# Decoder layer on one core: the second block of x is loaded and transposed earlier

## The chip, the cores and the metric

The kernel runs on one core of a Trainium2 chip. The metric is the device time of one execution in microseconds (us). Weights and activations lie in HBM and are brought into the on-chip memory by DMA. TensorE (PE) multiplies matrices, VectorE (DVE) and ScalarE (ACT) do the elementwise work, GpSimd (POOL) a few small jobs, and SyncE (SP) issues most loads.

## The reference

One layer of a decoder for 256 tokens of width 1024, in float32, with 16 heads of 64:

```python
y = rmsnorm(h, norm_mix)            # h = x, (1, 256, 1024)
q, k, v = split(y @ w_in, 3)        # w_in (1024, 3072)
s = q @ k.T * dh ** -0.5 + rel_bias[rel_bucket(dist)]     # causal, per head
h = h + softmax(s) @ v @ w_out
h = h + square(relu(rmsnorm(h, norm_mlp) @ mlp_up)) @ mlp_down
return rmsnorm(h, final_norm)
```

With 256 tokens there is one block of attention, so every query sees all keys at or before its own place. The root mean square norm divides each token's row by a factor of its own and multiplies each of the 1024 columns by a gain.

## The kernel before

The 256 tokens are two blocks of 128 (`tb` = 0, 1), and the 1024 columns are eight slices of 128 (`k` = 0 to 7). A product needs its operand with the columns on the partitions, so x is turned slice by slice on TensorE against a unit matrix (`transposes_first`, L326). VectorE takes the turned slices out of their banks and multiplies them by the gain of each column into `yF` (`yT_whole`, L1039). The factor of each token is found beside this: ScalarE squares and sums the rows (L811, L814, L819) and takes a root (L732), VectorE takes the reciprocal (`root_inverse`, L1020). TensorE spreads this factor over the partitions with one product against the unit matrix (`spread_factor`, L336), and VectorE multiplies `yF` by it (`yT_scaled`, L1031). The result is split into a high and a low part, since most products of the kernel run in three passes over such parts; ScalarE makes the high part, and GpSimd (block 0) or VectorE (block 1, L1045) the low part.

The first weight tile, 256 columns of v, is used whole and unsplit (`v_first`, L372). It is the product of `yF` before the per-token factor, which ScalarE puts on afterwards. Each slice k is one product, which the profile shows as two matmul instructions. This tile comes in four pieces of 256 KB, two slices each, with a semaphore of their own (`v_piece` and, for the last, `raw_full[0]`). The other weight tiles are 1 MB each, and go through four slots.

SyncE issues the loads in a fixed order: x's first block in two halves of 256 KB (L228), the first two v pieces (L233), x's second block whole, 512 KB (L231), the other two v pieces (L233), then the first q tile in two halves (L235, L236), and then the tiles in turn (L222). The load of the fifth tile goes into slot 0 again, so it waits for both first v units.

TensorE's order in the head is written out: a few products on constants while nothing has landed (L603), the transposes of block 0 with the turning of the gains (L321) among them, `v_first(0)`, `v_first(1)`, then the first q tile (L411, L417). Inside `v_first(0)` stand, ahead of slice 3, the spread of block 0's factor and, ahead of slice 4, the eight transposes of block 1. `v_first(1)` begins with the spread of block 1's factor.

Banks: block 0's slices are turned into banks 4, 4, 6, 6, 5, 5, 5, 5 and block 1's into 6, 6, 6, 6, 7, 7, 7, 7 (`FIRST`). So block 1's transposes may only begin when VectorE has taken slices 2 and 3 of block 0 out of bank 6, which is what `yf_done` at 2 says. VectorE's order in the head is: weight block 0 (slices 0 to 1, 2 to 3, 4 to 7), reciprocal 0, scale block 0 in two halves, weight slices 0 to 3 of block 1, reciprocal 1, weight slices 4 to 7 of block 1, scale block 1 in two halves, and the two low parts of block 1.

Of the kernel before, what the change touches and what calls it, by code (L numbers as in the profile page):

```python
# [87 lines left out]
def build(nc, x, rel_bias, norm_mix, norm_mlp, mlp_up, mlp_down, w_in, w_out, final_norm,  # L88
# [9 lines left out]
    with ExitStack() as ctx:  # L98
# [3 lines left out]
        def sem(name):  # L102
            return ctx.enter_context(nc.semaphore(name))
# [70 lines left out]
        q_first, fill_made, yf_done = sem("q_first"), sem("fill_made"), sem("yf_done")  # L174
# [22 lines left out]
        def cols(slot_tensor, slot):  # L197
            return slot_tensor[:, slot, :].rearrange("p (k n) -> p k n", k=KB)
# [16 lines left out]
        @block.sync  # L215
        def _(sp):
            def load(slot, src, split):

                if split is not None:
                    sp.wait_ge(lo_done, split)  # L220
                n = CE // src.shape[1]
                nc.sync.dma_start(raw[:, slot, :].rearrange("p (k n) -> p k n", n=n), src  # L222
                                  ).then_inc(raw_full[slot], 16)


            for b in range(2):
                own = slice(b * 512, (b + 1) * 512)
                nc.sync.dma_start(h_sb[:, 0, own], x_rows[0][:, own]).then_inc(x_half[b], 16)  # L228
            for i in range(PIECES):
                if i == 2:  # L230
                    nc.sync.dma_start(h_sb[:, 1, :], x_rows[1]).then_inc(x_next, 16)  # L231
                ks = slice(i * KB // PIECES, (i + 1) * KB // PIECES)
                nc.sync.dma_start(cols(raw, 0)[:, ks, :], w_in_v[:, ks, 2 * D:2 * D + CW]  # L233
                                  ).then_inc(v_piece[i] if i < PIECES - 1 else raw_full[0], 16)
            nc.sync.dma_start(cols(raw, 1)[:, 0:4, :], w_in_v[:, 0:4, 0:CW]).then_inc(q_first, 16)  # L235
            nc.sync.dma_start(cols(raw, 1)[:, 4:8, :], w_in_v[:, 4:8, 0:CW]).then_inc(raw_full[1], 16)  # L236
            for t, (c, part) in enumerate(IN_PARTS):
                if t > WHOLE:
                    own = slice(PART_BASE[part] + c * CW, PART_BASE[part] + (c + 1) * CW)
                    if t == SLOTS:  # L240
                        sp.wait_ge(unit_done, TB)
                    load(t % SLOTS, w_in_v[:, :, own], 2 * (t - SLOTS - WHOLE) + 2 if t > SLOTS else None)
            for q in range(CHUNKS_OUT):
                load(q, w_out_v[:, 2 * q:2 * q + 2, :], 2 * (OUT0 + q - SLOTS - WHOLE) + 2)
            with sp.Fori(0, CHUNKS_UP // 2) as i:
                for r in range(2):
                    load(2 * r, up_v[:, :, bass.ds(i * 2 * CW + r * CW, CW)], 8 * i + SPLIT0 - 6 + 4 * r)
                    load(2 * r + 1, down_v[:, bass.ds(i * 4 + 2 * r, 2), :], 8 * i + SPLIT0 - 4 + 4 * r)
            for tb in range(TB):
                def quarters(rows_of):  # L250
                    return rows_of.rearrange("p (a n) -> p a n", a=4)[:, 0:4:3, :]

                for b in range(2):
                    sp.wait_ge(left_ready, 2 * tb + b + 1)
                    sp.wait_ge(right_ready, 2 * tb + b + 1)
                    if b == 0:
                        nc.sync.dma_start(out_rows[tb][:, 256:768], y_sb[:, tb, 256:768]).then_inc(stored, 16)
                    else:
                        nc.sync.dma_start(quarters(out_rows[tb]), quarters(y_sb[:, tb, :])).then_inc(stored, 16)
            sp.wait_ge(stored, 16 * 2 * TB)  # L260
            sp.wait_ge(bias_stored, 16)
# [51 lines left out]
        def _(pe):  # L313
            mm = nc.tensor.matmul

            def transposes_first(tb):

                for k in range(KB):
                    if tb == 0 and k == 4:
                        pe.wait_ge(mix_loaded, 16)  # L320
                        nc.tensor.transpose(bank[MIX][:, 0:KB], mix_rows[:], ident[0:KB, 0:KB]).then_inc(mix_turned, 1)  # L321
                    if tb == 0 and k % 4 == 0:
                        pe.wait_ge(x_half[k // 4], 16)
                    if tb == 1 and k == 0:
                        pe.wait_ge(x_next, 16)
                    last = nc.tensor.transpose(bank[FIRST[tb][k]][:, k % 4 * P:(k % 4 + 1) * P],  # L326
                                               h_sb[:, tb, k * P:(k + 1) * P], ident[:])
                    if k in ((1, 3, 7) if tb == 0 else (3, 7)):
                        last.then_inc(yt_done, 1)

            def spread_factor(tb):

                pe.wait_ge(rstd_done, tb + 1)
                per_row = stat[:, tb, RSTD:RSTD + 1]
                same = bass.AP(tensor=per_row.tensor, offset=per_row.offset, ap=[per_row.ap[0], [0, P]])
                mm(bank[SPREAD[tb]][:, 0:P], same, ident[:], start=True, stop=True).then_inc(spread_done, 1)  # L336
# [19 lines left out]
            def v_first(tb):  # L356

                acc = bank[UNIT[tb]][:, 0:CW]
                wf = cols(raw, 0)
                for k in range(KB):  # L360
                    if k == 3 and tb == 0:
                        spread_factor(0)
                    if k == 4 and tb == 0:
                        transposes_first(1)
                    if k == 0 and tb == 1:
                        spread_factor(1)
                    if k in ((0, 2, 4) if tb == 0 else (0, 4)):
                        pe.wait_ge(yf_done, k // 2 + 1 if tb == 0 else k // 4 + 4)
                    if tb == 0 and k % (KB // PIECES) == 0:
                        i = k // (KB // PIECES)  # L370
                        pe.wait_ge(v_piece[i] if i < PIECES - 1 else raw_full[0], 16)
                    last = mm(acc, yF[:, k, tb * P:(tb + 1) * P], wf[:, k, :], start=(k == 0), stop=(k == KB - 1))  # L372
                last.then_inc(unit_done, 1)
# [234 lines left out]
            pe.wait_ge(ident_made, 1)  # L608
            transposes_first(0)
            v_first(0)  # L610
            v_first(1)

            first_tile("q")
# [677 lines left out]
```

## Time and profile before

| | us |
|---|---|
| median of 3 runs | 300.0 |
| the three runs | 299.81, 300.0, 300.75 |
| the profiled execution | 301.47 |
| its span in the trace | 299.6 |
| TensorE busy in that span | 292.3 |
| VectorE busy | 199.7 |
| ScalarE busy | 164.4 |

The profile is of one execution. Its span runs from the first to the last instruction in the trace, and the execution's own time has a little more around it. Times in the trace count from the start of the span. "Busy" is the time in which an engine has at least one instruction in work. A row with "x8" groups eight instructions.

### The profile page before, as it was taken

To read this page: it belongs to the slowest core of one execution; us is meant where nothing else is said; L and a number is where in the kernel's file an instruction comes from. 1 tells how busy PE (TensorE), PEld (TensorE's weight loads), DVE (VectorE), ACT (ScalarE), POOL (GpSimd) and SP (SyncE) were. 2 spreads that over 40 slices of the span, in tenths; PEclk is the share of its full clock that TensorE was granted. 3 is DMA by queue.
4 is the path that set the end of the run, shared out by engine and by line. 5 is a ranking of instruction groups with operands and counts; after the bars stand their busy time and mean duration, and the time that the engine had idled before them with its cause. 6 is when DMAs were issued, how large, how long until landed. Compare 5 with 4: busy or idle time off the path is not lost.

```text
span 299.6 us, 4480 instructions
## 1 busy us (share of the span) xinstructions
PE 292.3 (98%) x1597; PEld 249.4 (83%) x1597; DVE 199.7 (67%) x379; ACT 164.4 (55%) x297; POOL 15.5 (5%) x33
## 2 busy tenths in 40 slices
PE   8999999999999999999999999999999999999992
PEld 6788898888888888888888888888888888888882
DVE  2687768797887458896666567467467467467542
ACT  4694656763875537766356355355354454444443
POOL 0317401100000000000000000000000000000000
PEclk9999999999999999999999999999999999999999
DMA  6999997558206370688547457557556555620003
GB/s 214 354 331 332 318 309 258 184 201 286 98 1 202 110 251 3 210 280 258 164 157 261 142 165 255 144 182 235 149 195 216 166 198 196 192 88 2 0 14 126
DMA packets 36844, 55.77 MB, mean 186 GB/s; under 512 B 1096, under 2 KB 30304, under 8 KB 36832
## 3 DMA queue, kind: packets, MB, share of 16 engines
q1 hardware_dynamic: 35888, 52.43, 54.3%
q0 software_dynamic: 928, 3.17, 3.5%
q8 instruction: 8, 0.13, 0.2%
q14 instruction: 4, 0.03, 0.0%
q10 hardware_dynamic: 16, 0.00, 0.0%
HBM read 54.53 MB, written 1.07 MB: 186 GB/s over the span
## 4 chain that ended last, share of the span: by engine, by line
PE 96%; DMA 2%; ACT 0%; SPq 0%; issue 0%; ACTq 0%; DVE 0%
PE bank L507 37%; PE bank L425 26%; PE bank L432 13%; PE bank L411 2%; PE bank L372 2%; DMA raw<-in_a_w_in_dram 2%; PE bank L478 2%; PE bank L449 1%; PE bank L417 1%; PE bank L495 1%; PE bank L569 1%; PE bank L451 1%; PE bank L450 1%; PE bank L467 1%; PE bank L465 1%; PE bank L386 1%
## 5 line engine op out<-in xcount | busy, mean ns | idle before, releaser
L951 DVE TENSOR_TENSOR w_lo<-raw,w_hi 128x1024 fp32r<-128x1024 f32 x94 | 113.0, 1222 | 43.0 <-ACT w_hi L687 41.8
L687 ACT CAST w_hi<-raw 128x1024 fp32r<-128x1024 f32 x93 | 95.4, 1049 | 34.1 <-PE bank L507 32.9
L425 PE MATMUL bank<-yT,w_hi 128*128 128x512 f32 x336 | 81.4, 391 | 0.0
L425 PEld LDWEIGHTS bank<-yT,w_hi 128*128 128x128 f32 x336 | 62.2, 188 | 12.8 <-DVE w_lo L951 0.3
L507 PE MATMUL bank<-w_hi,hT 128*128 128x512 f32 x256 | 71.8, 390 | 0.0
L507 PEld LDWEIGHTS bank<-w_hi,hT 128*128 128x128 f32 x256 | 47.1, 188 | 9.0
L432 PEld LDWEIGHTS bank<-yT,w_lo 128*128 128x128 f32 x336 | 44.0, 191 | 2.2
L432 PE MATMUL bank<-yT,w_lo 128*128 128x256 f32 x336 | 44.7, 283 | 0.0
L507 PE MATMUL bank<-w_lo,hT 128*128 128x512 f32 x128 | 40.2, 390 | 0.0
L791 ACT COPY part<-bank 128x256 f32<-128x256 f32 x32 | 11.8, 370 | 35.4 <-PE bank L432 34.3
L507 PEld LDWEIGHTS bank<-w_lo,hT 128*128 128x128 f32 x128 | 24.0, 188 | 5.2
L1119 DVE TENSOR_TENSOR z_sb<-bank,part 128x256 f32<-128x256 f32 x32 | 13.5, 420 | 21.4 <-ACT part L791 21.4
L795 ACT CAST hT<-s_sb 128x256 fp32r<-128x256 f32 x32 | 13.0, 407 | 13.8 <-DVE s_sb L1121 13.8
L507 PE MATMUL bank<-w_hi,oT 128*128 128x512 f32 x64 | 19.6, 398 | 0.0
L774 ACT ACTIVATE probs<-probs,negmax 128x128 f32<-128x128 f32 (+1 forms) x32 | 14.2, 445 | 5.2 <-DVE negmax L1072 5.0
L1121 DVE SCALAR_TENSOR_TENSOR s_sb<-z_sb 128x256 f32<-128x256 f32 x32 | 13.6, 425 | 1.1
L1126 DVE TENSOR_TENSOR hT<-s_sb,hT 128x256 fp32r<-128x256 f32 x32 | 13.3, 418 | 1.0 <-ACT hT L795 1.0
L507 PEld LDWEIGHTS bank<-w_hi,oT 128*128 128x128 f32 x64 | 11.8, 188 | 2.5 <-issue 0.2
L766 ACT ACTIVATE part<-bank 128x256 f32<-128x256 f32 x16 | 6.1, 380 | 11.7 <-PE bank L432 9.7
L507 PE MATMUL bank<-w_lo,oT 128*128 128x512 f32 x32 | 11.0, 390 | 0.0
L1072 DVE CUSTOM_DVE_ANT_0 probs<-bank,bias_sb 128x128 f32<-128x128 f32 (+1 forms) x32 | 9.8, 347 | 0.2 <-PE bank L467 0.2
L372 PE MATMUL bank<-raw,probs 128*128 128x256 f32 x32 | 7.9, 385 | 1.2 <-DMA raw<-in_a_w_in_dram 1.0
(108 smaller groups left out, 254.3 us busy)
## 6 DMA issues: line engine op xcount, KB each, us to landing
raw<-in_mlp_up_dram SPq DMA_DIRECT2D x16, 1024.0 KB, 5.5
raw<-in_mlp_down_dram SPq DMA_DIRECT2D x16, 1024.0 KB, 4.8
raw<-in_a_w_in_dram SPq DMA_DIRECT2D x10, 1024.0 KB, 8.4
raw<-in_a_w_out_dram SPq DMA_DIRECT2D x4, 1024.0 KB, 4.8
bias_sb<-bias_by_distance POOLq DMA_DIRECT2D x4, 512.0 KB, 4.9
raw<-in_a_w_in_dram SPq DMA_DIRECT2D x4, 256.0 KB, 6.4
raw<-in_a_w_in_dram SPq DMA_DIRECT2D x2, 512.0 KB, 8.6
out_dram<-y_sb SPq DMA_DIRECT2D x4, 256.0 KB, 2.2
```

The costliest lines, as they stand in the source:

```text
L372: last = mm(acc, yF[:, k, tb * P:(tb + 1) * P], wf[:, k, :], start=(k == 0), stop=(k == KB - 1))
L425: mm(dst[:], wh[:, k, i * P:(i + 1) * P], yT[:, k, :, :], start=(k == 0), stop=False, skip_group_check=True)
L432: last = mm(dst[:, 0:T], wl[:, k, i * P:(i + 1) * P], yT[:, k, HI, :], start=False, stop=(k == KB - 1), skip_group_check=True)
L507: last = mm(bank[ACC[tb][c]][:], lhs(l), w[:, r, c * 512:(c + 1) * 512], start=first, stop=(stop and l == LO), skip_group_check=True)
L687: nc.scalar.copy(w_hi[:, slot, part_of], raw[:, slot, part_of]).then_inc(hi_done, 1)
L774: last = nc.scalar.activation(probs[:, j, own], probs[:, j, own], ACT.Exp, bias=negmax[:, j, tb:tb + 1], scale=-1.0, accum_out=rowsum[:, j ...
L791: nc.scalar.copy(part[:, i, :], bank[UP[i]][:, T:2 * T]).then_inc(upart_done, 1)
L795: nc.scalar.copy(hT[:, par, i, HI, :], s_sb[:, i, :]).then_inc(hhi_done, 1)
L951: v.tensor_tensor(w_lo[:, slot, own], raw[:, slot, own], f32(w_hi[:, slot, own]), ALU.subtract).then_inc(lo_done, 1)
L1119: v.tensor_tensor(z_sb[:, i, :], bank[UP[i]][:, 0:T], part[:, i, :], ALU.add).then_inc(z_done, 1)
L1121: v.scalar_tensor_tensor(s_sb[:, i, :], z_sb[:, i, :], 0.0, z_sb[:, i, :], ALU.max, ALU.mult).then_inc(s_done, 1)
L1126: v.tensor_tensor(hT[:, par, i, LO, :], s_sb[:, i, :], f32(hT[:, par, i, HI, :]), ALU.subtract).then_inc(hT_ready, 1)
```

## The change

Two places are touched. On SyncE's queue the load of x's second block moves from behind the second v piece to behind the first one. In `v_first(0)` the eight transposes of block 1 move from ahead of slice 4 to ahead of slice 2, with an explicit wait for `yf_done` at 2 in front of them. Since the spread of block 0's factor stands ahead of slice 3, it now comes behind the transposes, and before it came ahead of them. VectorE's, ScalarE's and GpSimd's orders are as they were.

```diff
             for i in range(PIECES):
-                if i == 2:
+                if i == 1:
                     nc.sync.dma_start(h_sb[:, 1, :], x_rows[1]).then_inc(x_next, 16)
                 ks = slice(i * KB // PIECES, (i + 1) * KB // PIECES)
                 nc.sync.dma_start(cols(raw, 0)[:, ks, :], w_in_v[:, ks, 2 * D:2 * D + CW]
...
                 for k in range(KB):
                     if k == 3 and tb == 0:
                         spread_factor(0)
-                    if k == 4 and tb == 0:
+                    if k == 2 and tb == 0:
+                        pe.wait_ge(yf_done, 2)
                         transposes_first(1)
                     if k == 0 and tb == 1:
                         spread_factor(1)
```

## Rows read from the trace of the kernel before

**Rows 1.** The page: busy us of each engine, share of the span, instructions

```profile
PE 292.3 (98%) x1597; PEld 249.4 (83%) x1597; DVE 199.7 (67%) x379; ACT 164.4 (55%) x297; POOL 15.5 (5%) x33
```

**Rows 2.** Stretch, its length, busy us (instructions) by engine, PEclk, DMA share, GB/s

```profile
8.20:294.40 286.20, 286.13 (x1576) 244.77 (x1576) 196.47 (x367) 159.44 (x286) 14.83 (x27) 1.00 0.58 187
```

**Rows 3.** The chain of waits, in order of time: start us, us, what

```profile
2.22 5.83 DMA raw<-in_a_w_in_dram
...
8.19 0.67 PE bank L372 x2
8.86 0.22 PE bank L336 x2
9.08 0.43 PE bank L372 x2
9.52 1.06 PE bank L326 x8
10.58 1.73 PE bank L372 x8
12.31 0.22 PE bank L336 x2
...
15.98 3.67 PE bank L411 x16
...
32.72 1.84 PE bank L425 x8
```

**Rows 4.** DMA issues, KB, us to landing: p0, then xn

```profile
raw<-in_a_w_in_dram SPq DMA_DIRECT2D x1, 256.0 KB, 4.1
...
h_sb<-in_x_dram SPq DMA_DIRECT2D x1, 512.0 KB, 6.7
```

**Rows 5.** Timeline of SyncE's queue: start us, us, engine, line, operation

```profile
1.75 0.94 SPq L233 DMA_DIRECT2D raw<-in_a_w_in_dram  x2
2.73 0.47 SPq L231 DMA_DIRECT2D h_sb<-in_x_dram  x1
```

**Rows 6.** By stretches, the head; columns as in rows 2

```profile
0.00:4.00 4.00, 3.14 (x9) 2.63 (x10) 0.28 (x2) 1.80 (x2) 0.65 (x6) 1.00 0.45 144
4.00:5.00 1.00, 1.00 (x6) 0.67 (x4) 0.00 (x0) 0.39 (x3) 0.00 (x0) 1.00 0.89 236
5.00:6.00 1.00, 0.86 (x6) 0.60 (x5) 0.65 (x4) 0.83 (x3) 0.00 (x0) 1.00 1.01 273
6.00:7.00 1.00, 0.97 (x4) 0.68 (x4) 0.97 (x3) 0.00 (x0) 0.00 (x0) 1.00 0.93 351
7.00:8.00 1.00, 0.16 (x1) 0.00 (x0) 0.00 (x0) 0.00 (x0) 0.00 (x0) 1.00 0.99 327
```

**Rows 7.** Timeline: k0 and k1, VectorE's passes, weight load of spread 1

```profile
6.03 1.13 PE L372 MATMUL bank<-raw,probs 128*128 128x256 f32 x4 [0.17 <-DVE probs L1039]
...
9.12 1.29 DVE L1031 TENSOR_TENSOR y_sb<-probs,bank 128x512 f32<-128x512 f32 x2 [2.15 <-PE bank L336]
...
11.02 0.16 DVE L1020 RECIPROCAL stat<-stat 128x1 f32<-128x1 f32 x1
...
11.93 0.41 PEld L336 LDWEIGHTS bank<-ident,stat 128*128 128x128 f32 x2
```

**Rows 8.** Timeline behind spread 1, and slot 0's load with its landing

```profile
14.04 1.29 DVE L1045 TENSOR_TENSOR yT<-y_sb,yT 128x512 fp32r<-128x512 f32 x2 [0.20 <-ACT yT L739]
...
16.01 0.37 SPq L222 DMA_DIRECT2D raw<-in_a_w_in_dram  x1
...
raw<-in_a_w_in_dram SPq DMA_DIRECT2D x1, 1024.0 KB, 7.3
```

**Rows 9.** Timeline: constant products, weight loads of block 0's eight transposes

```profile
0.86 3.33 PE L603 MATMUL bank<-const-float32-1.0 128*128 128x256 f32 x8 [0.86 <-PEq L1282]
...
3.77 0.87 PEld L326 LDWEIGHTS bank<-ident,h_sb 128*128 128x128 f32 x4
...
5.17 0.45 PEld L326 LDWEIGHTS bank<-ident,h_sb 128*128 128x128 f32 x4
```

## Prediction

> **What bounds the kernel now.** I read four views, in this order. First the page's engine line: TensorE is busy 292.3 us of a 299.6 us span [rows 1]. That alone says little, so second the busy time by stretches: from 8.2 to 294.4 us TensorE has 286.13 us of work in 286.20 us [rows 2]. There is no hole after 8.2 us that could swallow a delay or hide a gain. Whatever TensorE does earlier or later at the head moves the end by the same amount, and only the order of the head counts. Third, the chain of waits shows the one wait in the head that the chain passes through: a load of 5.83 us ends at 2.22 + 5.83 = 8.05 us, and TensorE's next product starts at 8.19 [rows 3]. This is the second weight piece (k = 2, 3) of the first v tile. The products before it start at 6.03 and end at 7.16 [rows 7], so TensorE stands still for 1.03 us. Fourth, the landings. I call the pieces p0 to p3 and x's second block xn. With the issue times [rows 5] and the times to landing [rows 4], p0 lands at 1.75 + 4.1 = 5.85, p1 at 8.05 and xn at 2.73 + 6.7 = 9.43. p2 and p3 have landed when slices 4 to 7 want them: these run from 10.58 with no wait [rows 3].
>
> **What the change does to the loads.** It adds and removes no instruction: eight transposes, one spread product and one 512 KB load change place, and one wait is added. Before, the order is p0, p1, xn; after, it is p0, xn, p1. The issue of xn takes SyncE 0.47 us [rows 5], and it only trades places; the engines that move the data are at 0.89 to 1.01 of their time from 4 to 6 us either way [rows 6]. Nothing lies between xn and p1 on that queue but these two. When does xn land now? Two ways of reading give the answer. (a) Between p1 and xn 512 KB took 9.43 - 8.05 = 1.38 us. In the new order xn ends at p1's old byte count plus 256 KB, so at 8.05 + 1.38/2 = 8.74. (b) By the bytes moved in each stretch [rows 6], summed: 0.576 MB by 4 us, 0.812 by 5, 1.085 by 6, 1.436 by 7, 1.763 by 8. A 256 KB load is 0.262 MB. The bytes through p0 (0.786) are moved by 4.89, through p1 (1.049) by 5.87, through xn (1.573) by 7.42. So the landing comes 0.96 us after the bytes for p0, 2.18 for p1, 2.01 for xn. Bytes through p0 and xn alone (1.311) are moved by 6.64; with 2.01 to 2.18 that gives 8.65 to 8.82. I take 8.74. Both ends are kept: with p0's lag of 0.96 xn lands at 7.60; if the slow step from p0 to p1 (2.20 us for 256 KB) holds for each 256 KB of whatever stands in that place, xn lands at 5.85 + 4.40 = 10.25. p1 closes the same sum of bytes as xn did, so it lands at about 9.43.
>
> On the lag the Trainium skill has a rule, "DMA: Bandwidth & Descriptors", section "Anatomy of one DMA": a transfer has a fixed cost of about 2.0 us, most of it the confirmation of the last byte. By that rule alone xn would land at an estimated 8.64. The trace agrees for p1 and xn (2.18, 2.01) and not for p0 (0.96).
>
> **TensorE's path after.** Steps from the chain [rows 3]: a product pair k is 0.43 us when TensorE is already running, 0.67 when it has just stood still; a spread product is 0.22; eight transposes are 1.06; k = 4 to 7 together are 1.73. The old head was 8.19 + 0.67 (k2) + 0.22 (spread 0) + 0.43 (k3) + 1.06 (transposes) + 1.73 = 12.31, then spread 1 to 12.53. The new one starts 0.14 after xn's landing, as the old one did after p1's: 8.88 + 1.06 (transposes) = 9.94; + 0.43 (k2, p1 is there at 9.43) = 10.37; + 0.22 (spread 0) = 10.59; + 0.43 (k3) = 11.02; + 1.73 = 12.75 (p2 and p3 keep their place in the queue, and are wanted 0.44 us later than before). Without more, spread 1 would end at 12.97: 0.44 us later than 12.53. The landing is 0.69 later, and 0.24 comes back since k2 no longer starts from standstill.
>
> **A wait that turns up behind it.** Spread 0 used to end at 9.08, with 3.23 us of TensorE work behind it before spread 1. Now the transposes stand in front of it, and only 0.43 + 1.73 = 2.16 us stand behind. Spread 1 needs the reciprocal of block 1's norm. On VectorE that reciprocal is queued behind four passes: scale block 0 twice, which waits for spread 0, then the first weighting of block 1. They start at 9.12, and the reciprocal runs 11.02 to 11.18 [rows 7]: 2.10 us from the end of spread 0. ScalarE's share (square of block 1, then a root) starts with xn's landing and so is 0.7 us earlier; it does not bind. So the reciprocal is ready at 10.59 + 2.10 = 12.69, and TensorE is ready for spread 1 at 12.75. That looks just in time, but the old trace loaded spread 1's weights at 11.93, 0.60 us before its end at 12.53, ahead of the running products. With the reciprocal last, this lead is gone: from the release to the end of spread 1 it is again the standstill overhead (8.05 to 8.86 for a 0.43 us pair: 0.38 us) plus 0.22, so 12.69 + 0.60 = 13.29. Against 12.53 this is **+0.76 us**, of which 0.32 is the new wait. Bounds of this term: 0 if the weight load still slips in, 0.38 if all of the overhead shows.
>
> **What follows is carried along.** The second v unit and then the first q tile come behind spread 1. VectorE scales block 1 after spread 1, and its last low part ends at 14.04 + 1.29 = 15.33, while the q tile starts at 15.98 in the chain and needs that half only at k = 4 [rows 3, 8]. All of this hangs on spread 1 and moves with it, so the distance is kept. The next load that waits for the v products is slot 0's, issued at 16.01, landing 7.3 later at 23.3. It would go 0.76 later, but its tile is wanted by TensorE at 32.72 [rows 3, 8]; over 9 us of cover. The added wait (bank 6 must have been read) asks for VectorE's second 128x256 pass, which is the very count that k2 waited for already; k2's old wait ended with p1's load [rows 3] and not with this pass, so the pass is done by 8.05 and, with xn at 8.74, it costs nothing. Sum on the profiled run: 299.6 + 0.76 = 300.4 us of span. The profiled execution took 301.47 in all, the median of the three runs shown is 300.0; I add the 0.76 to the median: **300.8 us**.
>
> **The rivals.**
> 1. *xn lands early, p1 does not* (at or before 8.2). Transposes fill the gap, but k2 waits for p1's 9.43: 9.43 + 0.14 + 0.67 + 0.22 = 10.46 for spread 0, 12.56 for the reciprocal, 13.16 for spread 1: +0.63, 300.6. It speaks for it that xn has larger packets and the stretch with it moves 351 GB/s, against 236 to 273 before [rows 6]. Against it: the lag was already 2 us for p1.
> 2. *Both land with p0's lag.* xn 7.60, p1 7.42 + 0.96 = 8.38. Transposes end at 8.80, k2 9.23, spread 0 9.45, reciprocal 11.55, spread 1 12.15: -0.38, 299.6. The step in the lag between p0 and p1 would have to be made by p1's own place behind p0. The skill ("DMA: Bandwidth & Descriptors", section "Latency and other measured facts") has HBM latency at 0.2 us on average and 2 us under high load, which would allow both lags; the trace shows both, and no row says what load makes the step.
> 3. *xn does not come forward* (the slower side). A load is complete only with its last straggler. If the standstill between p0's and p1's landing belongs to the place behind p0, the larger xn stands in it. Landing at the old 9.43 gives 9.57 + 1.06 + 0.43 + 0.22 = 11.28 for spread 0, 13.38, 13.98: +1.45, 301.5; landing at 10.25 gives +2.27, 302.3. For it: 2.20 us for p1's 256 KB, where xn's 512 KB took 1.38. Against it: the bytes moved on at 236 to 351 GB/s in that time [rows 6]. It decides from a landing of 8.88 on (+0.9 us), only 0.14 behind my value. This is also the rival in which the change does not do what it says.
> 4. *TensorE's rate falls in the longer stop.* The stop grows from 1.03 to 1.72 us. The granted clock is 1.00 (2.4 GHz) in every stretch [rows 6], yet the first four transposes took 0.87 us of weight loads and the next four 0.45, and the constants before them began at 0.86 [rows 9], half the rate until some point before 5.17. If that came back for as long as it lasted at the start (0.86 to about 5, 4.1 us), it would cost half of it, 2.05, on top: +2.8, 302.8. The 1.03 us stop in the old trace did no such thing: pairs behind it are at 0.43.
>
> **How the numbers follow.** Chances: forecast with xn at 8.4 to 9.1, 0.48; rival 1, 0.15; rival 2, 0.12; rival 3, 0.21; rival 4, 0.04. A measurement of this kernel can tell about 0.3%, 0.9 us, from no change. The forecast and rival 1 lie inside that, but some 0.14 of the forecast's 0.48 has xn later than 8.88 and so lies beyond it; with rivals 3 and 4 that makes slower 0.38. Faster by 0.9 would need even more than rival 2: 0.05. The rest, 0.57, is no change to tell. The range: the low end takes in most between rival 2 and rival 1 (299.8), the high end goes to rival 3's first price with some spread of the runs (301.7); its 302.3 and rival 4 are left out, as is half of rival 2.
>
> **What would show it.** In the profile of the changed kernel: TensorE stands still from 7.16 until xn's landing; transposes start at 8.9 (8.2 or less: rival 1 or 2; 9.2 or more: rival 3). k2 follows the transposes with no wait for a weight piece (a wait of it: rival 1). VectorE starts scaling block 0 at 10.6 instead of 9.12. The chain goes from spread 0 through VectorE's passes to spread 1, with a small stop of TensorE at about 12.8 (none: the term of 0.32 is wrong). The q tile starts at 16.7 instead of 15.98. Behind 17 us nothing but the shift. The prediction is wrong if a later stretch shows another sum of TensorE's work, or if p1 lands much before 9.4.

## The result and the profile after

| | before | after |
|---|---|---|
| median of 21 runs each, us | 300.33 | 301.26 |
| lowest and highest, us | 299.81, 301.1 | 300.3, 303.07 |
| ratio, 95% interval | | 1.0035 (1.0025 to 1.0044) |
| the profiled execution, us | 301.47 | 301.10 |
| its span, us | 299.6 | 299.3 |

The changed kernel is slower by 0.35%, about 1.05 us. That is what the forecast said (300.8 against 300.0, a ratio of 1.0027) in sign and nearly in size. But the two profiled executions say the opposite: 299.3 us of span after, 299.6 before. That contradiction is the thread of what follows. The chain of waits of the changed kernel (start us, us, what):

```profile
1.75 0.43 SPq L233
...
2.22 5.55 DMA h_sb<-in_x_dram
7.78 0.14 issue
7.91 1.07 PE bank L326 x8
8.98 0.43 PE bank L373 x2
9.41 0.22 PE bank L336 x2
9.63 2.16 PE bank L373 x10
11.79 0.38 PE bank L336 x2
12.17 3.46 PE bank L373 x16
```

Line for line it is the head that was forecast: TensorE restarts behind xn's load, then come eight transposes, k2, spread 0, k3 to k7, and a spread 1 that takes 0.38 us of the chain where it took 0.22 [rows 3]. The landings (DMA issues: KB, us to landing) of xn, issued at 2.22, and of p1, issued at 2.73:

```profile
h_sb<-in_x_dram SPq DMA_DIRECT2D x1, 512.0 KB, 5.6
...
raw<-in_a_w_in_dram SPq DMA_DIRECT2D x1, 256.0 KB, 5.7
```

xn lands at 7.77, which is 1.66 us earlier than in the profile of before [rows 4, 5] and 0.97 earlier than the forecast's 8.74; p1 lands at 8.43, against 9.43 forecast and 8.05 before. So the forecast had the right chain with landings that were all too late. The timeline around the two waits (start us, us, engine, line, operation):

```profile
6.44 1.10 PE L373 MATMUL bank<-raw,probs 128*128 128x256 f32 x4 [0.20 <-DVE probs L1040]
...
7.91 1.07 PE L326 MATMUL bank<-ident,h_sb 128*128 128x128 f32 x8 [0.37 <-DMA h_sb<-in_x_dram]
...
11.48 0.15 DVE L1021 RECIPROCAL stat<-stat 128x1 f32<-128x1 f32 x1
...
11.68 0.30 PEld L336 LDWEIGHTS bank<-ident,stat 128*128 128x128 f32 x2 [0.29 <-DVE stat L1021]
```

TensorE stops from 7.54 to 7.91 for xn, and its weight loads stop for 0.29 us for the reciprocal that was forecast to come last. Behind the head nothing changed. By stretches, TensorE has no hole (columns as in rows 2):

```profile
10.00:293.00 283.00, 283.00 (x1560) 242.30 (x1559) 195.52 (x366) 157.66 (x282) 15.26 (x27) 1.00 0.58 186
```

### The profile page after: what moved, and what is told of

It reads as the page before. It is cut to its first block, busy times and chain, and to the rows that moved or that the text cites. A ratio compares the mean times of both kernels' runs of the same rounds, so it can differ in the third digit from the quotient of the medians.

```text
span 299.3 us, 4481 instructions
## 1 busy us (share of the span) xinstructions
PE 292.6 (98%) x1597; PEld 249.6 (83%) x1597; DVE 199.7 (67%) x379; ACT 164.6 (55%) x297; POOL 15.9 (5%) x33
## 3 DMA queue, kind: packets, MB, share of 16 engines
HBM read 54.53 MB, written 1.07 MB: 186 GB/s over the span
## 4 chain that ended last, share of the span: by engine, by line
PE 96%; DMA 2%; ACT 0%; SPq 0%; issue 0%; ACTq 0%; DVE 0%
PE bank L508 37%; PE bank L426 26%; PE bank L433 13%; PE bank L412 2%; PE bank L373 2%; DMA h_sb<-in_x_dram 2%; PE bank L479 2%; PE bank L418 1%; PE bank L450 1%; PE bank L496 1%; PE bank L570 1%; PE bank L452 1%; PE bank L451 1%; PE bank L468 1%; PE bank L466 1%; PE bank L387 1%
## 5 line engine op out<-in xcount | busy, mean ns | idle before, releaser
L1089 DVE TENSOR_SCALAR probs<-probs,rinv 128x128 f32<-128x128 f32 (+1 forms) x32 | 8.5, 315 | 0.0
```

## The experiments

Two measures are used throughout: the ratio to before, from timed runs, and the end of spread 1 in the profile, in short S: 12.31 + 0.22 = 12.53 before [rows 3], 12.17 after. In the diffs, "before" and "after" are the two kernels of this case.

### The kernel before, twice more

No edit.

> The kernel before once more. Theory 1 (landings vary, and the one profiled execution of before was a late one: 301.47 us where the median is 300.3): the second weight piece lands near 7.0 us instead of 8.05, TensorE restarts about 1 us earlier, spread 1 ends near 11.5 instead of 12.53, span near 298.6. Rival (the profile was typical, and the 0.9 us of the change come from elsewhere): landing at 8.0, spread 1 ends at 12.5, span 299.6. Timed against itself it gives a ratio of 1.000.

Measured: ratio 1.0003 (0.9993 to 1.0013). The second weight piece landed at 6.52 and S is 10.97, both about 0.5 us earlier still than theory 1 had them. Its chain:

```profile
1.75 4.07 DMA raw<-in_a_w_in_dram
5.82 0.14 issue
5.96 1.53 PE bank L372 x6
7.49 0.22 PE bank L336 x2
7.71 0.43 PE bank L372 x2
8.14 0.87 PE bank L326 x8
9.02 1.73 PE bank L372 x8
10.75 0.22 PE bank L336 x2
10.97 3.46 PE bank L372 x16
```

The 1.03 us stop of [rows 3] is not there. k0, k1 and k2 run as one piece of 1.53 us, and the transposes follow k3 without a wait. The landings of p1 (issued 2.22) and xn (issued 2.73):

```profile
raw<-in_a_w_in_dram SPq DMA_DIRECT2D x1, 256.0 KB, 4.3
...
h_sb<-in_x_dram SPq DMA_DIRECT2D x1, 512.0 KB, 5.0
```

p1 lands at 6.52, before TensorE is done with k1; xn lands at 7.73, while TensorE is still at work on spread 0 and k3. Span 298.0, time 299.87: this is an ordinary run of the kernel before. The execution that the prediction was read from took 301.47, above every one of the 21 timed runs; of the 78 further timed runs of before that the experiments were compared with, two came near it (301.2 and 301.35).

> The kernel before, one more look, for the spread of the landings. Theory: the second weight piece lands at 6.0 to 6.6 and TensorE does not stop for it, end of spread 1 at 11.0 +- 0.3, span 298.0 +- 0.3; x's second block at 7.6 to 7.8, under cover. Rival (the profile of before was the usual case): piece at 8.0, span 299.6.

Measured: 300.32 us, span 298.5, S = 11.44. p1 lands at 2.22 + 4.8 = 7.02 and no stop for it appears in the chain. The landing is 0.4 us later than the theory's range and S 0.1, but both are far from the rival's (8.0, span 299.6). Theory 1 holds: what [rows 3] shows as the bound of the head was a rare late execution.

### Only the loads

```diff
-                if i == 2:
+                if i == 1:
                     nc.sync.dma_start(h_sb[:, 1, :], x_rows[1]).then_inc(x_next, 16)
```

> Only the load order of the change (x's second block ahead of the second weight piece); the transposes stay ahead of slice 4. Theory 1 (what counts is when the load lands behind which TensorE restarts): slice 2 waits for the second piece at about 8.4, then 8.4 + 0.14 + 0.67 + 0.22 + 0.43 + 1.06 + 1.73 + 0.22 = 12.87 for the end of spread 1, 0.7 later than with the whole change (12.17); +1.3 us against before. Theory 2 (the shortened lead of the block 0 spread costs, not the landing): the spread stands ahead of the transposes again, so no stop ahead of spread 1 and 0 to +0.3 us against before.

Measured: 301.84 us, ratio 1.0070 (1.0048 to 1.0092), by the ratio 2.1 us slower than before. The chain:

```profile
2.73 5.66 DMA raw<-in_a_w_in_dram
8.39 0.14 issue
8.52 0.67 PE bank L372 x2
```

p1 lands at 8.39, as computed, and S is 12.67. Against an ordinary before with S between 11.0 and 11.4 that is 1.2 to 1.7 us; the timed 2.1 is more than the 1.3 expected, so the profiled execution (301.55, the second lowest of six) was probably one of the better ones. Theory 2 is out: with the spread in its old place the kernel is slower still. The load order alone delays p1 by more than 1 us, and only the transposes in the gap make it bearable.

### Only the transposes

```diff
-                    if k == 4 and tb == 0:
+                    if k == 2 and tb == 0:
+                        pe.wait_ge(yf_done, 2)
                         transposes_first(1)
```

> Only the transposes of block 1 move ahead of slice 2; the loads stay in the order of before. Theory 1: TensorE stands still until x's second block lands in its old place behind the second piece, 0.6 to 1.6 us later than in the changed kernel: +1.6 to +2.5 us against before, the stop at 7.2 to 8.5 or 9.4. Theory 2: the lead of the spread is as short as in the changed kernel, so the same +0.9 us and no more.

Measured: 301.46 us, ratio 1.0044 (1.0031 to 1.0057), +1.3 us. The chain:

```profile
2.73 4.87 DMA h_sb<-in_x_dram
7.61 0.14 issue
7.74 1.06 PE bank L326 x8
...
11.62 0.38 PE bank L336 x2
```

The whole change has +1.05 us here and +1.2 below, so this is slower than the changed kernel by no more than the intervals can hold. It lies below the 1.6 that theory 1 asked for, which its interval (0.9 to 1.7 us) just holds, and does not decide between the two theories. xn landed at 7.60 in its old place, as early as in the changed kernel. From this one execution I concluded that the load order does not bring xn forward at all, and put that to the test below. It was a weak ground: the profiled execution took 300.87, the lowest of the five, 0.6 us under their median.

### The spread of block 0 ahead of the transposes

```diff
-                    if k == 3 and tb == 0:
-                        spread_factor(0)
                     if k == 2 and tb == 0:
                         pe.wait_ge(yf_done, 2)
+                        spread_factor(0)
                         transposes_first(1)
```

> The changed kernel with the spread of block 0's factor put ahead of the eight transposes (its reciprocal is ready at 7.0, before x's second block lands). Both theories agree that the stop of about 0.3 us ahead of spread 1 goes; they differ in what is left. Theory 1: the later restart is left, +0.6 us against before. Theory 2: nothing is left, 0 +- 0.2 us.

> spread_first again, for the one result that contradicted my theory: it was at 1.0016, while the same order of TensorE with the loads of before was at 1.0041. If the load order is worth 0.7 us there, this is 1.001 to 1.0025 again and x's second block lands at 7.3 to 7.8; if that was chance, 1.003 or more.

Measured: 1.0016 (1.0006 to 1.0027), 300.51 us, and the second time 1.0009 (0.9997 to 1.0020), 300.37 us: +0.5 and +0.3 us, between the two theories. The chain of the second:

```profile
6.24 1.10 PE bank L372 x4
7.34 0.22 PE bank L336 x2
7.56 0.98 PE bank L326 x8
8.54 2.59 PE bank L372 x12
11.13 0.22 PE bank L336 x2
```

Spread 1 is back at 0.22 us, so the stop ahead of it has gone, and spread 0 begins before xn's landing at 2.22 + 5.2 = 7.42 instead of behind the transposes. From xn's landing to S it is 11.35 - 7.42 = 3.93 us here and 12.17 - 7.77 = 4.40 in the changed kernel (and 4.40 again in its repetition): 0.47 us for the place of one spread product. Of this 0.22 is the product, 0.16 the stop behind it, and 0.09 comes from transposes that do not start from a standstill (0.98 against 1.07). TensorE waits for xn in neither profile of this kernel, and in the first it came to the transposes only at 7.83 with xn there at 7.3. The cleaner measure is therefore turn2_spread_old below, which does wait for xn: 12.48 - 8.52 = 3.96, so 0.44. The timed runs of this kernel and the changed one differ by 0.2 to 0.3%, 0.6 to 0.9 us, with an uncertainty of about 0.5; the 0.44 to 0.47 is inside that. This is the part of the change's cost that had nothing to do with loads. Which wait the remaining 0.3 to 0.5 us over the kernel before are, the two profiles do not show.

### The changed kernel again, and the same order of TensorE with the loads of before

> The changed kernel once more, timed on the chip of the next three. Theory (the head sets the time: span = end of spread 1 + 287.05 us in all six profiles so far, 12.53/299.6, 12.17/299.3, 10.97/298.0, 12.67/299.7, 11.99/299.0, 11.52/298.6): ratio 1.003 to 1.004; x's second block lands at 7.3 to 7.8, not earlier than in the old order (7.6 to 7.7); TensorE stops for it, and a little again ahead of spread 1. Rival (something behind the head differs too): the difference of span and end of spread 1 is more than 0.2 us off 287.05.

Measured: 301.23 us, ratio 1.0040 (1.0023 to 1.0056). xn lands at 7.96, a little later than the theory had it (7.3 to 7.8), S = 12.36, span 299.4. The difference of span and S is 287.04, so nothing behind the head differs.

```diff
(against spread_first)
-                if i == 1:
+                if i == 2:
                     nc.sync.dma_start(h_sb[:, 1, :], x_rows[1]).then_inc(x_next, 16)
```

> Transposes ahead of slice 2 with the block 0 spread ahead of them, as in spread_first (+0.5 us), but with the loads in the order of before. Theory (the load order does not bring x's second block forward; what costs is that the transposes stand in front of two slices that used to cover its landing): landing at about 7.7, restart 7.84, spread 1 ends at 7.84 + 1.06 + 0.86 + 1.73 + 0.22 = 11.7, ratio 1.001 to 1.003, the same as spread_first within 0.3 us. Rival (the new order does bring it forward by 0.4 to 0.7 us): that much slower than spread_first, ratio 1.003 to 1.004.

Measured: 301.29 us, ratio 1.0041 (1.0028 to 1.0054). The chain:

```profile
2.73 5.79 DMA h_sb<-in_x_dram
8.53 0.04 issue
8.57 1.10 PE bank L326 x8
9.67 2.59 PE bank L372 x12
12.26 0.22 PE bank L336 x2
```

My theory fell and the rival in the text holds. With spread_first at 1.0016 and 1.0009 and this at 1.0041, and intervals that do not meet (their nearest ends are 1.0027 and 1.0028), the new load order is worth 0.25 to 0.32%, 0.75 to 0.95 us, to a kernel that turns the block early with spread 0 ahead of it. The four kernels that turn the block ahead of slice 2, as ratios to before:

| | spread 0 behind the transposes | spread 0 ahead of them |
|---|---|---|
| loads of before | 1.0044 | 1.0041 |
| loads of the change | 1.0035, 1.0040 | 1.0016, 1.0009 |

Only the step to the last corner is clear of noise. With the spread behind, the load order is worth 0.1 to 0.3 us, and with the loads of before the spread's place is worth 0.1 us; the intervals of these pairs overlap nearly whole. The 0.44 us that the profiles show for the spread's place fit into them, but the timed runs show it with the new loads alone. The upper row has five and six runs. The landing of xn is 8.52 here. Over all profiles with xn as one load it was 9.43, 7.73, 8.33, 7.60, 8.52, 7.95 and 8.33 us in the old place, mean 8.27, and 7.77, 7.72, 7.32, 7.96 and 7.42 in the new one, mean 7.64. So the order brings xn forward by 0.6 us in the mean, but single executions scatter by as much, and without the late 9.43 the old mean is 8.08 and the gain 0.4. One execution of each (7.60 and 7.77) had misled me.

### One slice of cover back

```diff
(against before)
-                    if k == 4 and tb == 0:
+                    if k == 3 and tb == 0:
                         transposes_first(1)
```

> The kernel before with one edit: the transposes ahead of slice 3, not 4 (loads as before, spread 0 ahead of them). Theory of the cover (each slice of 0.43 us ahead of the transposes hides that much of the landing at 7.7): slices 0 to 2 and the spread last from 5.96 to 7.7, so the stop is 0.1 to 0.2 us and the ratio 1.000 to 1.001. Rival (any move of the transposes forward costs, for instance by what VectorE gets later): 1.002 or more.

Measured: 300.37 us, ratio 1.0009 (1.0000 to 1.0018), +0.3 us. xn lands at 7.95 and TensorE waits for it after spread 0:

```profile
2.73 5.22 DMA h_sb<-in_x_dram
7.96 0.04 issue
8.00 1.09 PE bank L326 x8
```

The products before it end at 7.86, so only 0.14 us are lost. With the old load order and spread 0 in front, the step from slice 4 to 3 costs 0.3 us and the step on to 2 another 1.0 (1.0041). So the cover theory holds in kind: a move costs little while the cover is as long as the landing needs, and much once it is shorter. In size the second step is more than the 0.43 us of its slice; the landing of 8.52 in that profile, against 7.95 here, shows part of why.

### The second block in two loads

```diff
(against spread_first)
-                    nc.sync.dma_start(h_sb[:, 1, :], x_rows[1]).then_inc(x_next, 16)
+                    nc.sync.dma_start(h_sb[:, 1, 0:512], x_rows[1][:, 0:512]).then_inc(x_next, 16)
+                    nc.sync.dma_start(h_sb[:, 1, 512:D], x_rows[1][:, 512:D]).then_inc(x_last, 16)
...
-                    if tb == 1 and k == 0:
-                        pe.wait_ge(x_next, 16)
+                    if tb == 1 and k % 4 == 0:
+                        pe.wait_ge(x_last if k else x_next, 16)
```

> spread_first (+0.5 us) with x's second block in two loads of 256 KB, both directly behind the first weight piece, each with its own semaphore; the transposes of slices 0 to 3 wait for the first alone. Theory (the cost left is the stop of TensorE until x's second block has landed): half of the transposes move into the stop, so 0.3 to 0.5 us come back, ratio 1.000 to 1.001. Rival (the cost is the later landing of the weight pieces behind it): nothing comes back, 1.0015 to 1.002, and slice 2 waits for its piece.

Measured: 300.29 us, ratio 1.0006 (0.9997 to 1.0015). That is 0.0003 and 0.0010 under the two runs of spread_first, so up to 0.3 us came back, but the intervals overlap and the gain is not shown. The theory's premise is not either: a stop for xn is in neither profile of spread_first. The chain has no load in it at all:

```profile
0.86 3.33 PE bank L604 x8
4.18 0.85 PE bank L327 x4
...
6.28 1.33 PE bank L373 x4
7.62 0.22 PE bank L337 x2
7.84 0.87 PE bank L327 x8
```

From its first product on, TensorE waits for no load here that the chain passes through. In a further kernel the second half is loaded behind p1 and turned ahead of slice 4:

```diff
(against halves)
+                if i == 2:
                     nc.sync.dma_start(h_sb[:, 1, 512:D], x_rows[1][:, 512:D]).then_inc(x_last, 16)
...
-                        transposes_first(1)
+                        transposes_first(1, range(4))
+                    if k == 4 and tb == 0:
+                        transposes_first(1, range(4, KB))
```

> As halves, but the second half of the block is loaded behind the second weight piece and turned ahead of slice 4: each load stands where it is wanted. Theory (stops only): first half lands near 7.0, second piece near 7.5, second half near 8.0, each just in time; ratio 0.999 to 1.000, and the runs spread less than those of before (1.5 us between lowest and highest), since a late second piece is covered by four transposes. Rival (more and smaller loads cost landing time): 1.001 or more, with a stop at slice 2 or at the second four transposes.

Measured: 300.35 us, ratio 1.0012 (1.0002 to 1.0021). No gain and no narrower spread (300.17 to 301.26). The ratio is the rival's, but the stop that the rival asked for is not in the profile: its chain passes through no load. What makes its slower runs slow I did not see.

### Fewer constant products at the start

```diff
(against before)
-FILL = (256, 256, 256, 128)
+FILL = (256, 256, 256)
```

These products compute nothing of the output.

> The kernel before with the last of the four constant products of the start left out (256, 256, 256 columns; these products compute nothing of the output). In two profiles the chain runs from them through the first transposes with no load in it. Theory (the head is TensorE's own from the start): the transposes start 0.2 us earlier, ratio 0.9992 to 1.0. Rival (they also bring the clock up): the second four transposes are at half rate (0.87 us of weight loads instead of 0.45) more often, ratio 1.000 to 1.002.

Measured: 300.25 us, ratio 1.0006 (0.9993 to 1.0018), no difference to tell. In the profile the weight loads of the second four transposes take 0.63 us where they took 0.45 [rows 9], which is inside what the kernel before shows by itself (0.42 to 0.71). The transposes begin at 3.67 where they began at 3.98, but k0 still waits for its own piece, which lands at 5.80. An earlier start of the transposes had nothing to gain there.

## Why the prediction was right, and where it was not

**TensorE without a hole behind 8.2 us, so the head alone sets the time: right.** In all fourteen profiles the span less S is 287.01 to 287.13: 299.6 - 12.53, 299.3 - 12.17, 298.0 - 10.97, 298.5 - 11.44, 299.7 - 12.67 and so on.

**What the head waits for before the change: wrong, and the most instructive step.** The prediction took the stop of 1.03 us for p1 [rows 3] as the kernel's state. It was not: in the six other profiles with the old load order p1 lands at 6.1 to 7.0, and in both others of the kernel before k2 follows k1 at once. Nor was p1 alone the bound in the late execution, for xn stood right behind it:

```profile
9.48 0.86 PEld L326 LDWEIGHTS bank<-ident,h_sb 128*128 128x128 f32 x8 [0.37 <-DMA h_sb<-in_x_dram]
```

The weight loads of the transposes waited 0.37 us for xn. Had p1 been in time, TensorE would have been done with k2, spread 0 and k3 at 7.16 + 0.43 + 0.22 + 0.43 = 8.24 and would have stood still until xn's 9.43 instead. With the steps of [rows 3] S would again be about 9.48 + 1.06 + 1.73 + 0.22 = 12.5, an estimate. The chain of waits names one load; here a second one set nearly the same start. The sign was there to be read. The prediction itself set 301.47 for the profiled execution beside a median of 300.0 and then just added its difference to the median. The 1.1 to 1.5 us between it and the medians (300.33, 300.0) are the late landings of p1 and xn: S is 12.53 there, and 10.97 and 11.44 in the others. It also follows that the change had no stop to fill. What it did was to put the transposes, which k2 and k3 (0.86 us) and spread 0 had covered, in front of their cover.

**How far the new order brings xn forward: about right in size, wrong in level.** Forecast was 0.69 us earlier (9.43 to 8.74). The means over all profiles are 8.27 and 7.64, 0.6 earlier, or 0.4 without the late execution. The level was 1.1 to 1.4 us too late in both orders, for it came from the same late execution. The step that failed is the lag of 2.01 to 2.18 us between moved bytes and landing, taken as lasting: counted from the packets of each trace it is 1.96 to 2.02 us for p1 and xn in that execution, and 0.7 to 1.4 us in the eleven other profiles with xn as one load. The fixed cost of about 2.0 us that the prediction sets beside it from the Trainium skill ("DMA: Bandwidth & Descriptors", section "Anatomy of one DMA") stands there for transfers that GpSimd issues, and these are SyncE's; here the measurement decides. p1's landing moves from 6.1 to 7.0 back to 8.0 to 8.6 in the five profiles of the new order, and that would cost (loads_only, 1.0070) if the transposes were not in front of it.

**TensorE's path from xn's landing to S: right.** Forecast 13.29 - 8.74 = 4.55 us, measured 4.40 twice. Each step is in the chain above with the number used (1.07, 0.43, 0.22, 2.16).

**The new wait ahead of spread 1: right in kind, twice too large.** It is there in both profiles of the changed kernel. From the end of spread 0 (9.63) to the end of the reciprocal (11.63) it is 2.00 us where 2.10 were forecast, and the release to S is 0.54 where 0.60 was. So it costs 0.38 - 0.22 = 0.16 us instead of 0.32. What the prediction did not price is that spread 0 itself could have stood in the stop: its place costs 0.44 to 0.47 in all. A slip beside it changes nothing: VectorE's queue ahead of the reciprocal holds three passes, not four, as the lines of [rows 7] and the 2.10 us have it.

**Why the number came out nearly right.** Forecast: both ends of the difference from one late execution, 12.53 to 13.29, +0.76. Measured: from S of 10.97 and 11.44 to S of 12.17 and 12.36, about +1.06. Both ends moved down, the lower one by 1.3 us and the upper one by 1.0, and the errors nearly cancelled. That is luck and no merit of the landings. Its S of 13.29, carried through with the 287.07 us behind it and the 1.87 us around the span, would have been 302.2, outside its own range; only the step onto the median of ordinary runs brought it back. The sum of the new parts says the same: xn's landing at 7.64 (the mean) to 7.96 plus 4.40, against 11.2.

**Rivals.** Rival 1 (k2 waits for p1) did not occur: p1 at 8.43, k2 at 8.98. Rival 2's landings came nearest to what was measured (7.60 and 8.38 against 7.77 and 8.43), and its S of 12.15 is the measured 12.17. It had the mechanism that occurred, with a chance of 0.12. It gave a gain of 0.38 us because it measured against the late execution; against an ordinary one it is a loss of about 1 us. Rival 3 had the sign but not the cause. Rival 4: behind the stop, which is short (0.4 us), pairs are at 0.43 us, and so they are behind the stop of 0.99 us in turn2_spread_old; the 1.72 us of the forecast did not come about.

**What stays open.** Why p1 and xn landed 1 to 2 us late in the one execution of before. By the prediction's estimate p1's bytes had been moved by 5.87 and the landing came 2.18 later. The trace leads one step further: of the packets of the queue that carries SyncE's loads, eight that start between 4.5 and 6.5 us took over 0.5 us each there (up to 0.90), where the mean packet of that stretch takes under 0.08. In the other profiles of the old order there are none (p1 lands at 6.1 to 6.6) or two to three (6.9 to 7.0). So a late landing goes with a few slow packets; what makes them slow is open, and no experiment brought it about. It is also not shown why the runs of the changed kernel scatter up to 303.07; that xn's landing varies by 0.6 us in five profiles explains only a part.

No version beat the kernel before. The best of the changed ones, halves at 1.0006, cannot be told from it.

## What to carry to other kernels

Set the profiled execution's time beside the median before reading a stop out of it; where they differ by more than the change is worth, look for the landings that were late (there can be a second one right behind the one that the chain names), and take the time of a load from several executions. A step that needs a late load should stand behind all the work that doesn't need it; moving it forward to fill a stop pays only if that stop is there in ordinary runs. When a block moves in a hand-written order, look at what small producer it is moved ahead of: one spread product behind the transposes instead of ahead of them cost 0.44 to 0.47 us of the head through VectorE's queue and its own time.

## What the runs showed of the hardware

The granted clock reads 1.00 (2.4 GHz) in every stretch of every head, but TensorE runs at half rate for a time at the start, and the end of that time differs from execution to execution of nearly the same program. The weight loads of the first and the second four transposes, in spread_first2:

```profile
3.77 0.50 PEld L326 LDWEIGHTS bank<-ident,h_sb 128*128 128x128 f32 x4
...
4.58 0.42 PEld L326 LDWEIGHTS bank<-ident,h_sb 128*128 128x128 f32 x4
```

In spread_first, the same kernel, and for k0 and k1 behind them:

```profile
5.17 0.71 PEld L326 LDWEIGHTS bank<-ident,h_sb 128*128 128x128 f32 x4
6.03 1.17 PEld L372 LDWEIGHTS bank<-raw,probs 128*128 128x128 f32 x4
```

Four loads are 0.42 us at the full rate and 0.71 or 0.87 at the half [rows 9], and k0 and k1 take 1.17 us here and 0.73 in most others. So the full rate was there by about 4.5 us in one execution, and in the other the half rate reaches into k0 and k1, past 6 us: the first three of their four weight loads take 0.29 to 0.34 us each, where they take 0.18 to 0.19 in spread_first2. In the two profiles of the changed kernel, where TensorE waits for xn until 7.77 and 7.96, a late full rate costs nothing. In spread_first, with xn there at 7.3, TensorE comes to the transposes only at 7.83. In the order of before it can be seen: of its two later executions, the one with 0.42 for the second four has S = 10.97, the one with 0.71 has S = 11.44. That they go together is seen; that the rate makes the 0.47 us was not tested, and p0's landing would do as well: it came at 5.82 in the first and 6.30 in the second, and k0 started 0.14 and 0.13 us behind it.
